# Hybrid decoder trunk: the last state update left out, an output block moved, and residual sums taken bank by bank

### What does this kernel compute?

```python
for layer in range(2):                     # SEQ = 256, D_MODEL = 1024
    u = rms_norm(h, mix_norm_g[layer])
    proj = u @ w_in[layer]
    o_rwkv, v_first = rwkv7_group(...)     # 4 heads x 64, state passed along the sequence, then group norm, bonus, gate
    o_att = dilated_attention_group(...)   # 6 heads x 64
    o_gla = gla_group(...)                 # 6 heads x 64, chunks of 64, state passed from chunk to chunk
    mixed = jnp.concatenate([o_rwkv, o_att, o_gla], axis=-1)
    h = h + mixed @ w_out[layer]
    u = rms_norm(h, ffn_norm_g[layer])
    if layer % 2 == 0:
        h = h + swiglu(u, ...)             # dense, width 2816
    else:
        h = h + moe_swiglu(u, ...)         # top 2 of 8 experts, width 3584
return rms_norm(h, final_norm_g)

# inside _gla_chunked (the RWKV group passes its own state along in the same sense)
def step(state, inp):
    kv_n, decay_n = inp
    return state * decay_n[..., None] + kv_n, state   # each chunk reads the state before it
_, s_before = lax.scan(step, zeros, (kv, decay))      # the state behind the last chunk is dropped
```

### Which lines change?

The GLA scan and the RWKV scan no longer form or fold in a state behind their last chunk, and the counts of their semaphores are adapted. The fourth output block (index 3), which stood behind the RWKV scan's last chunk, now stands behind the sum for the mean in the group norm. The last output block and the last step of the dense mixer signal each bank as its last matmul is issued, and VectorE adds each bank to the residual on its own signal.

```diff
+NOUT = NCO - 1 + 4
...
-                    sp.wait_ge(S("wout_used"), l * NCO + i - NCI + 1)
+                    sp.wait_ge(S("wout_used"), l * NOUT + (1, 2, NOUT)[i - NCI])
...
                     pe.wait_ge(S("u_chunk"), l * NCH + n + 1)
-                    for p in range(RP):
-                        cc = slice(p * P, (p + 1) * P)
-                        mm(bank[4][:, cc], tokm[rows, 1, t, cc], uu[rows, t, cc], start=True, stop=False)
-                        last = mm(bank[4][:, cc], tokm[rows, 2, t, cc], tokm[rows, 3, t, cc], start=False, stop=True)
-                    last.then_inc(S("ds_done"), 1)
-                    out_block(l, n)
+                    if n < NCH - 1:
+                        for p in range(RP):
+                            cc = slice(p * P, (p + 1) * P)
+                            mm(bank[4][:, cc], tokm[rows, 1, t, cc], uu[rows, t, cc], start=True, stop=False)
+                            last = mm(bank[4][:, cc], tokm[rows, 2, t, cc], tokm[rows, 3, t, cc], start=False, stop=True)
+                        last.then_inc(S("ds_done"), 1)
+                        out_block(l, n)
...
                 head_sum("ro_taken", l + 1, "mean_done", 2, flat(tmpC))
+                out_block(l, 3)
+                head_sum("cen_ready", l + 1, "var_done", 3, flat(tmpB))
                 out_block(l, 4)
-                head_sum("cen_ready", l + 1, "var_done", 3, flat(tmpB))
                 out_block(l, 5)
...
-                for p in range(GP):
+                for p in range(GP if n < NCH - 1 else 0):
                     cc = slice(p * P, (p + 1) * P)
                     last = mm(bank[6][:, cc], ktok[rows, t, cc], gv[rows, t, cc], start=True, stop=True)
-                last.then_inc(S("gds_done"), 1)
+                if n < NCH - 1:
+                    last.then_inc(S("gds_done"), 1)
...
+                    if i == 7 and m % 2:
+                        last.then_inc(S("wout_used"), 1)
-                if i in (2, 5, 7):
+                if i in (2, 5):
                     last.then_inc(S("wout_used"), 1)
...
+                    if type(c) is int and c == FT - 1 and m in (1, 3, 5):
+                        last.then_inc(S("last_down"), 1)
                 last.then_inc(S("down_done"), 1)
...
-                    if n < 3:
+                    if n < 2:
                         gla_state(n + 1)
...
-                add_residual("wout_used", NCO * (l + 1), OUT_BANKS)
+                for i, b in enumerate(OUT_BANKS):
+                    dve.wait_ge(S("wout_used"), l * NOUT + NCO + i)
+                    add_residual(i, b)
...
-                    add_residual("down_done", FT)
+                    for i in range(4):
+                        if i < 3:
+                            dve.wait_ge(S("last_down"), i + 1)
+                        else:
+                            dve.wait_ge(S("down_done"), FT)
+                        add_residual(i, i)
```

More of the change, by code:

```diff
@@ L660, in rwkv_scan @@
                     tk = slice(n * CH, (n + 1) * CH)
-                    pe.wait_ge(S("state_ready"), l * (NCH + 1) + n + 1)
+                    pe.wait_ge(S("state_ready"), l * NCH + n + 1)
                     for p in range(RP):
@@ L781, in gla_scan @@
                     hold(3, 1, T)
-                pe.wait_ge(S("gstate_ready"), l * (NCH + 1) + n + 1)
+                pe.wait_ge(S("gstate_ready"), l * NCH + n + 1)
                 for p in range(GP):
@@ L807, in gla_norm @@
                 pe.wait_ge(S("go_squared"), l + 1)
-                pe.wait_ge(S("gstate_ready"), (l + 1) * (NCH + 1))
+                pe.wait_ge(S("gstate_ready"), (l + 1) * NCH)
                 mm(bank[6][:, :], blk, gU[:, 0:512], start=True, stop=True)
@@ L1568, in take_result @@
                         if e + 1 == NE:
-                            act.wait_ge(S("last_down"), b + 1)
+                            act.wait_ge(S("last_down"), 3 + b + 1)
                         a(yrow_high[0:CAP, b * 512:(b + 1) * 512], bank[6 + b][0:CAP, :], ACT.Copy,
@@ L1854, in gla_state @@
                 def gla_state(n):
-                    dve.wait_ge(S("gds_done"), l * NCH + n + 1)
+                    dve.wait_ge(S("gds_done"), l * (NCH - 1) + n + 1)
                     three = [P, GP, P]
@@ L1872, in _ @@
                     .then_inc(S("gstate_ready"), 1)
-                dve.wait_ge(S("gstate_ready"), l * (NCH + 1) + 1)
+                dve.wait_ge(S("gstate_ready"), l * NCH + 1)
                 update_inverse(3)
@@ L1907, in _ @@
                     tt(uu[rows, t, :], bank[4][rows, 0:T], c0[rows, t, :], ALU.add).then_inc(S("u_chunk"), 1)
[L1908 to L1916, removed]
+                    if n < NCH - 1:
+                        dve.wait_ge(S("ds_done"), l * (NCH - 1) + n + 1)
+                        dve.wait_ge(S("state_ready"), l * NCH + n + 1)
+                        for p in range(RP):
+                            last = stt(sttmp[:, p, :], bank[4][:, p * P:(p + 1) * P], lc[:, p, n:n + 1], blk, ALU.mult,
+                                       ALU.mult)
+                        link(last)
+                        for p in range(RP):
+                            last = stt(st[:, p, :], st[:, p, :], lc[:, p, n:n + 1], sttmp[:, p, :], ALU.mult, ALU.add)
+                        last.then_inc(S("state_ready"), 1)
                     if n == 0:
@@ L1929, in _, with add_residual @@
                 tt(mixT[:, 0:RP, :], tmpC[:, :, :], gg[:, :, :], ALU.mult).then_inc(S("rmix_ready"), 1)
[L1930 to L1934, removed]
+                def add_residual(i, b):
+                    x = hT[:, 2 * i:2 * i + 2, :].rearrange("p a t -> p (a t)")
+                    tt(x, bank[b][:, :], x, ALU.add).then_inc(S("h_summed"), 1)
                 if l == 1:
```

### What did one profiled run look like?

The page is one execution under the profiler, slowest core; times in us unless marked ns, Lnnn a source line. Parts: engine busy times, 40 slices in busy tenths (PEclk is TensorE's granted clock), DMA queues, the critical chain, the costliest instruction groups (busy, mean ns, idle before and its releaser), DMA issues.

```text
span 1667.3 us, 31470 instructions
## 1 busy us (share of the span) xinstructions
PE 1638.8 (98%) x12892; PEld 1471.0 (88%) x12892; DVE 1238.3 (74%) x1793; ACT 1006.7 (60%) x1590; POOL 22.1 (1%) x25
## 2 busy tenths in 40 slices
PE   7999999999999999999999999999999999999997
PEld 7778889999977887899998989998999999989996
DVE  6745365554664535998988988988998978998996
ACT  5533244333633325777777777777777777777775
POOL 0002000000000200000000000000000000000000
PEclk9999999999999999999999999999999999999999
DMA  7430124455333014899999999999999999999992
GB/s 272 152 110 31 39 89 180 186 189 189 134 146 131 11 39 189 332 371 361 352 334 354 355 360 364 354 334 355 356 371 360 358 330 355 351 362 362 355 363 94
DMA packets 40966, 430.63 MB, mean 258 GB/s; under 512 B 4944, under 2 KB 5072, under 8 KB 6016
## 3 DMA queue, kind: packets, MB, share of 16 engines
q1 hardware_dynamic: 40784, 428.59, 68.6%
q0 software_dynamic: 48, 0.13, 0.1%
HBM read 427.66 MB, written 1.05 MB: 257 GB/s over the span
## 4 chain that ended last, share of the span: by engine, by line
PE 95%; DVE 3%; ACT 1%; DMA 1%; issue 0%; DVEq 0%; SPq 0%; ACTq 0%
PE bank L1033 38%; PE bank L1047 19%; PE bank L887 8%; PE bank L494 5%; PE bank L914 4%; PE bank L827 3%; PE bank L483 3%; PE bank L460 2%; PE bank L1102 1%; PE bank L1084 1%; PE bank L514 1%; PE bank L454 1%; DMA ring<-in_w_in 1%; DVE ring_low L1662 1%; PE bank L1013 1%; PE bank L616 1%
## 5 line engine op out<-in xcount | busy, mean ns | idle before, releaser
L1033 PE MATMUL bank<-w_high,x_low 128*96 128x256 f32 x1792 | 502.2, 280 | 0.0
L1033 PE MATMUL bank<-w_high,x_high 128*96 128x256 f32 x1792 | 501.2, 280 | 0.5 <-DVE ring_low L2080 0.5
L2080 DVE TENSOR_TENSOR ring_low<-ring,w_high 128x1024 fp32r<-128x1024 f32 x256 | 301.4, 1218 | 26.0 <-ACT w_high L1515 25.2
L1033 PEld LDWEIGHTS bank<-w_high,x_high 128*96 128x96 f32 x1792 | 290.3, 162 | 16.3 <-DVE ring_low L2080 0.6
L1033 PEld LDWEIGHTS bank<-w_high,x_low 128*96 128x96 f32 x1792 | 290.1, 162 | 0.0
L1033 PE MATMUL bank<-ring_low,x_high 128*96 128x256 f32 x1024 | 287.7, 281 | 0.0
L1515 ACT ACTIVATE w_high<-ring 128x1024 fp32r<-128x1024 f32 x256 | 256.2, 1054 | 0.0
L2080 DVE TENSOR_TENSOR lent_low<-lent,w_high 128x1024 fp32r<-128x1024 f32 x192 | 225.7, 1215 | 9.2 <-ACT w_high L1515 9.2
L1033 PE MATMUL bank<-lent_low,x_high 128*96 128x256 f32 x768 | 215.7, 281 | 0.0
L1515 ACT ACTIVATE w_high<-lent 128x1024 fp32r<-128x1024 f32 x192 | 192.3, 1056 | 0.0
L1033 PEld LDWEIGHTS bank<-ring_low,x_high 128*96 128x96 f32 x1024 | 165.7, 162 | 8.7
(11 more groups left out here) (337 smaller groups left out, 3060.2 us busy)
## 6 DMA issues: line engine op xcount, KB each, us to landing
ring<-in_moe SPq DMA_DIRECT2D x128, 1536.0 KB, 8.6
lent<-in_moe SPq DMA_DIRECT2D x96, 1536.0 KB, 8.7
ring<-in_ffn SPq DMA_DIRECT2D x22, 1536.0 KB, 6.3
ring<-in_w_in SPq DMA_DIRECT2D x18, 1536.0 KB, 6.3
ring<-in_w_out SPq DMA_DIRECT2D x4, 1536.0 KB, 6.3
ring<-in_w_out SPq DMA_DIRECT2D x2, 1024.0 KB, 4.9
ring<-in_w_in SPq DMA_DIRECT2D x2, 576.0 KB, 3.9
cst<-in_const SPq DMA_DIRECT2D x1, 1136.5 KB, 15.0
```

Of the source, the lines that this page charges most:

```text
L1033: last = mm(bank[4 + par][0:CAP, 0:2 * P], x_parts[e // 2 % 2][x][:, 4 * q + k, e % 2, :], w[y], start=(q + k + x + y == 0), stop=(q == 1 ...
L2080: tt(half(low_slot(c % MRING), q), half(slot(c % MRING), q), w_high[:, c % 2, q, :], ALU.subtract).then_inc(S("low_ready"), 1)
```

### How long did it take before?

| what | value |
|---|---|
| median of 3 runs (lowest to highest) | 1670.02 us (1669.74 to 1673.61) |
| the profiled execution: its time, its span | 1669.12 us, 1667.3 us |
| granted TensorE clock over the span | 0.998 |
| busy share: PE, DVE, ACT | 98%, 74%, 60% |
| chain that ended last, by engine | PE 95%, DVE 3%, ACT 1%, DMA 1% |
| chain, the lines of the experts | L1033 38%, L1047 19% |
| idle time of ACT before it rounds expert weights (L1515, both buffers) | 0.0 us |

### What did the forecast say?

TensorE was taken to bound the kernel (chain of waits 95% PE). Terms of 1.7, 2.2, 2.1 and 3.6 us sum to 9.6 us, or 1660.4 us; with possible returning pauses 1661.0 us, range 1658.6 to 1664.6.

### Faster or slower?

New time over old: 0.9924, so faster.

| kernel | median (lowest to highest), us | runs |
|---|---|---|
| before, beside the changed kernel | 1669.91 (1669.74 to 1673.61) | 4 |
| before, beside the first four experiments | 1670.07 (1669.38 to 1674.37) | 14 |
| changed | 1658.26 (1658.09 to 1659.26) | 4 |

The ratio is 0.9924, with a 95% interval of 0.9911 to 0.9938. The two medians are 11.65 us apart, a ratio of 0.9930; both are clear of the scatter. By it the change gains 11.3 us.

What follows compares the result with a forecast made beforehand.

Steps and rivals of the forecast that it cites:

- TensorE paces the experts: Experts behind both layers: ScalarE idles 0.0 us before rounding their weights, so time saved ahead should reach the end whole.
- States behind the last chunk: GLA and RWKV scans, both layers: forming the state lies on TensorE's chain; leaving it out saves 1.7 and 2.2 us.
- The moved block: Group norm, both layers: block behind the mean saves no TensorE work but removes the 1.03 us RWKV-output wait, together 2.1 us.
- Sums by bank: Norms behind last blocks and dense mixer: matmuls start at once, saving waits of 1.45, 1.43 and 0.77 us, together 3.6 us.
- the price of a pause: TensorE waits ahead of output blocks and norms: each removed wait was counted at its idle time, such as 1.03 us.
- may return as pauses: New joints of TensorE's queue: some saving may return at 0.2 to 0.4 us each, so 1661.0 us instead of 1660.4 us.
- that moving the block saves nothing on TensorE: Output block moved behind the mean: no TensorE time saved; 3.7 us of its work merely stands elsewhere.
- The strongest way to the other side: VectorE's bank reads slow TensorE's writes and shifted weight loads make experts wait: about 1676 us; chance of slower 0.02.

Runs made afterwards that it cites:

- the first four experiments: Against the kernel before: only states left out 1665.76 us, only block moved 1666.68, only signals by bank 1665.19; changed kernel with blocks 3 and 4 before variance 1661.12.

### Why was the prediction right in kind and too high by 2.7 us?

**Main cause of the measured outcome.** All three parts removed time from one chain that runs through TensorE, and their gains add up. With the states alone left out the first expert matmul came 3.86 us earlier, with the block alone moved 2.8 us, with the signals by bank alone (VectorE adds each finished bank to the residual while TensorE fills the next) 4.25 us, together 10.9 us; with all three it came 11.10 us earlier. The experts behind took 997.2 us in place of 997.36 us. So no part needs another, and nothing was given back. The prediction had read from ScalarE's idle time of 0.0 us that TensorE paces the experts; what shows it is that they start 11 us earlier and take no longer. The time went from 1669.6 us (the kernel before) to 1658.26 us, where 1661.0 us was forecast.

**States behind the last chunk: right.** Forecast: forming them is TensorE time on the chain, 1.7 + 2.2 = 3.9 us; with only this part the kernel took 1665.76 us, 3.8 us less than before, and had its 3.86 us on the chain.

**The moved block: mechanism right, size too small.** Forecast: nothing saved for TensorE itself, two waits of 1.03 us filled, 2.1 us. With the block alone moved the kernel took 1666.68 us, 2.9 us less. With all three parts, but the next output block moved as well, from behind the sum for the variance to ahead of it, the 1.03 us wait came back and the kernel took 1661.12 us in place of 1658.26 us. So two blocks (6.9 us) behind the variance are what covers the 4.3 us of the other engines (211.69 to 216.02 us in the chain of the kernel before, and 0.14 us more until TensorE starts), as the prediction said, while one block (3.45 us) doesn't. Each wait was worth about 1.3 us and not 1.03 us (2.59 us for the two that came back). And the block itself got cheaper: in the scan its sixteen instructions took 3.65 us on the chain, behind the mean 3.45 us.

**Sums by bank: mechanism right, size too small.** Forecast: three waits of 1.45, 1.43 and 0.77 us go, 3.6 us. With this part alone the kernel took 1665.19 us, and its chain was 4.25 us shorter. Between the end of the dense mixer's last step and the end of the norm's matmuls there were 1.43 + 3.72 us before and 3.46 us after: 1.7 us gained, not 1.43.

**The step that failed** is the price of a pause, on which the moved block and the sums by bank both rest: it was taken to be the idle time in the row, and the prediction then even added 0.6 us because savings "may return as pauses". What the runs showed in its place: a pause ahead of these blocks and norms cost its idle row and about 0.26 us more. Sixteen fp32 instructions take 3.45 us on the chain in a stream and 3.72 us when TensorE had been idle, thirty-two take 6.91 and 7.16 us. The chain of the kernel before already had both lengths:

```profile
207.36 3.45 PE bank L827 x16
...
224.75 3.72 PE bank L454 x16
```

The timeline shows two halves of it. In a stream the next group starts 0.17 us before the one ahead of it has ended, and its weight load has begun 0.2 us before its first matmul, so that the group takes 3.62 us; behind a pause nothing overlaps, load and matmul start together, and it takes 3.72 us. That this is real time and no habit of the view is shown by the kernel in which the 1.03 us wait had come back (1661.12 us). With 1.29 us of useless matmuls put into that wait in each layer it took 1660.84 us, no slower, where 0.5 us more were due if a pause cost its idle time alone. The Trainium skill, page "TensorE: Matmul & The Clock Gate", section "Step-by-step: what each phase is for", says that the drain of a matmul (its last columns leaving the array) overlaps the fill of the next and that an isolated one can't hide its drain; the trace agrees in kind, with 0.17 us of overlap. The Trainium skill, page "Perfetto Trace Analysis", section "Tensor Engine Instruction (MATMUL, LD_WEIGHTS)", says that ends of matmuls in a profile are estimated, not observed; hence the run with the filled wait was needed to settle it.

The 0.26 us is no constant. Ahead of the router the pause cost 0.07 us beyond its idle time: the router's sixteen instructions take 3.62 us on the chain behind the pause and 3.55 us in a stream, and there too the weight load starts together with the first matmul (both at 627.94 us in the changed kernel). The block in the scan looks the same, with load and matmul both at 197.08 us in the kernel before and 0.07 us of overlap, which makes its 3.65 us; behind the mean its first weights were loaded 0.43 us ahead of its first matmul (201.27 and 201.70 us in the changed kernel). So a second, smaller step failed as well: that moving the block saves nothing on TensorE. It saved 0.20 us a layer. This reading of starts was not isolated by a run.

**The account.** With four pauses of that kind (two ahead of the last two output blocks, two ahead of norms) at 0.26 us, 0.07 us at the router and 2 x 0.20 us for the block, the forecast sum of 9.6 us becomes 11.1 us, which is what the chain shows. Of the miss of 2.7 us, 1.5 us are that, 0.6 us the margin added for new pauses, and 0.4 us the level from which the sum was taken off: 1670.02 us, where 1669.6 us is used here. 1669.6 - 11.1 = 1658.5 us; 1658.26 us was measured. The remaining 0.2 us were not followed up: the experts' stretch is shorter by that much, and the stretch from the last norm to the end of the span scatters from 11.04 us (before) to 11.91 us (bank signals alone) between the profiles. The chain's work in it takes 8.04 us in each; what scatters lies behind it.

**The strongest way to the other side did not occur.** It had VectorE's reads of finished banks slow TensorE's writes, and the experts wait for their weights. The last two blocks took 7.15 us with these reads and 7.16 us without, and no wait of the experts for a transfer shows in the profile. The range ended at 1658.6 us on the low side because every doubt was taken to cost time.

### What carries over to other kernels?

When a wait on TensorE is to be priced, compare the length of the same group of matmuls in a stream and behind a wait, and add the difference (0.26 us at most places here, 0.07 us at one) to the idle time. Order work on TensorE so that what is independent stands where TensorE would otherwise wait longest for the other engines: the same block was worth about 1.3 us a layer behind the variance and not in front of it. A last accumulating block that signals each bank lets the readers run while it ends. With additions of 0.7 us against banks every 0.86 us three were over when the block ended, and as the next matmuls take the rows one bank after the other, the fourth was not waited for either.

### What did the runs show that was not expected?

- A pause of TensorE ahead of blocks and norms cost its idle row plus 0.26 us, so that 1.29 us of useless matmuls in a wait of 1.03 us were free; ahead of the router it was 0.07 us.
- The same sixteen-instruction block took 3.65 us on the chain between the chunks of the scan and 3.45 us behind the mean. The likely reason is that in the scan its first weight load starts no earlier than its first matmul, and behind the mean 0.43 us earlier. That was not isolated.
